# Weights of the output projection loaded during the recurrence's last norm, memory weights loaded a stage early, group norms on compact statistics, rotary sum in PSUM

**Trace summary.** One profiled execution on the slowest core, in us unless ns is written; L12 is line 12 of the kernel. 1 busy time (PEld: TensorE's weight loads), 2 busy tenths in 40 slices (PEclk: granted clock), 3 DMA queues, 4 the chain that ended last, 5 costly groups with the idle time before them and its releaser, 6 DMA issues. The chain is left out here.

```text
span 1823.5 us, 25428 instructions
## 1 busy us (share of the span) xinstructions
PE 1573.7 (86%) x10029; PEld 1197.4 (66%) x10030; DVE 968.0 (53%) x1434; ACT 560.6 (31%) x811; POOL 313.4 (17%) x239
## 2 busy tenths in 40 slices
PE   4999978789998499939959999999369999999987
PEld 3898756456664389817836567688257777777753
DVE  7099995534341755565512012345465558555847
ACT  4210132322234211122101022211145457545743
POOL 4354412500000200021246000022000000000011
PEclk9999989889998799969979999999669999999999
DMA  6211103000000000013247111022346759666985
GB/s 234 78 53 48 44 24 120 9 1 1 0 1 14 1 3 4 3 55 141 81 178 251 62 55 69 16 89 81 162 185 230 294 214 386 264 249 273 380 316 201
DMA packets 41390, 221.98 MB, mean 122 GB/s; under 512 B 6753, under 2 KB 9569, under 8 KB 32737
## 3 DMA queue, kind: packets, MB, share of 16 engines
q1 hardware_dynamic: 24464, 161.25, 23.3%
q0 software_dynamic: 9648, 33.75, 5.3%
q10 hardware_dynamic: 7200, 25.86, 3.6%
HBM read 183.10 MB, written 37.75 MB: 121 GB/s over the span
## 5 line engine op out<-in xcount | busy, mean ns | idle before, releaser
L2175 PE MATMUL ps<-ex_w_hi,ex_x_hi 128*128 128x512 f32 x352 | 140.5, 399 | 4.3 <-DVE ex_x_lo L2119 4.3
L2175 PE MATMUL ps<-ex_w_lo,ex_x_hi 128*128 128x512 f32 x352 | 140.2, 398 | 0.0
L2175 PE MATMUL ps<-ex_w_hi,ex_x_lo 128*128 128x512 f32 x352 | 140.1, 398 | 0.0
L442 PE MATMUL ps<-x_hi,w_hi 128*128 128x512 f32 x288 | 115.8, 402 | 0.0
L442 PE MATMUL ps<-x_lo,w_hi 128*128 128x512 f32 x288 | 114.1, 396 | 0.0
L442 PE MATMUL ps<-x_hi,w_lo 128*128 128x512 f32 x288 | 113.9, 396 | 0.0
L73 POOL TENSOR_TENSOR o_y<-o_z,o_gb 128x1024 f32<-128x1024 f32 x16 | 48.3, 3021 | 370.8 <-DVE o_z L67 370.8
L1759 PE MATMUL ps<-actT,xa_wq 128*128 128x512 f32 x256 | 110.5, 592 | 0.0
L280 DVE SCALAR_TENSOR_TENSOR head<-actT,conv_w,head 128x1024 f32<-128x1024 f32 x60 | 102.5, 1748 | 1.1
L1697 DVE COPY xa_qT<-ps 128x1024 f32<-128x1024 f32 x4 | 4.9, 1224 | 165.9 <-PE ps L1759 165.9
L1759 PEld LDWEIGHTS ps<-actT,xa_wq 128*128 128x128 f32 x256 | 48.6, 190 | 59.5 <-issue 59.3
(11 more groups left out here) (449 smaller groups left out, 3676.2 us busy)
## 6 DMA issues: line engine op xcount, KB each, us to landing
w_gate<-in_moe_wg SPq DMA_DIRECT2D x16, 2048.0 KB, 8.1
w_up<-in_moe_wu SPq DMA_DIRECT2D x16, 2048.0 KB, 10.6
w_down<-in_moe_wd SPq DMA_DIRECT2D x16, 2048.0 KB, 12.4
y_dram<-ex_y ACTq DMA_DIRECT2D x23, 512.0 KB, 10.8
w_raw<-in_w_t SPq DMA_DIRECT2D x22, 512.0 KB, 3.5
y_dram<-xa_zero_row POOLq DMA_DIRECT2D x17, 512.0 KB, 12.9
o_res<-x_dram SPq DMA_DIRECT2D x16, 512.0 KB, 3.3
x_dram<-o_y ACTq DMA_DIRECT2D x16, 512.0 KB, 3.0
```

Of the source, the lines that this page charges most:

```text
L442: mm = nc.tensor.matmul(ps[:, 2 * j + n, :], left[:, j, k, :], right[:, k, half], start=k == x == 0, stop=k == KT - 1 and x == 2)
L2175: mm = nc.tensor.matmul(ps[:, bank, :], left[:, k, :], right, start=k == z == 0, stop=k == KT - 1 and z == 2)
```

**Timings so far.**

- median of 3 runs: 1829.98 us (1828.91 to 1833.41)
- the profiled execution's own time: 1825.27 us
- its span in the profile: 1823.5 us
- mean granted clock of TensorE: 0.943
- busy: PE, PEld, DVE: 1573.7, 1197.4, 968.0 us
- busy: ACT, POOL: 560.6, 313.4 us
- HBM read, written: 183.10, 37.75 MB

**Reference program.**

```python
cols = x @ w_in[l]                                   # x = layer_norm(x, ...)
out_a = conv_mixer(a_val, a_gate, ...)               # 31 taps, then group_norm, silu
out_b, v_first = rwkv7_mixer(b_cols, ...)            # recurrence, then group_norm(o), (o + bonus) * g
out_c = gmlp_mixer(c_u, c_v, ...)
out_d = nsa_mixer(d_q, d_kc, d_vc, d_ks, d_vs, d_kw, d_vw, d_gate, ..., cos, sin)
mix = jnp.concatenate([out_a, out_b, out_c, out_d], axis=-1) @ w_out[l]
x = layer_norm(ALPHA * x + mix, ...)
x = layer_norm(ALPHA * x + mem_cross_attention(x, mem, wq, wk, wv, wo), ...)
x = layer_norm(ALPHA * x + moe_ffn(x, ...), ...)

def apply_rope(x, cos, sin):                         # q (4 heads), ks, kw
    x1, x2 = jnp.split(x, 2, axis=-1)
    return jnp.concatenate([x1 * cos - x2 * sin, x2 * cos + x1 * sin], axis=-1)
```

**Change tried.** The group norm (convolution and recurrence) computes the variance with the squares as the stationary operand: 16 matmuls give 2 columns each, 128 tokens x 32 values in all. One root and one reciprocal of 128 x 32 follow, and 32 matmuls with the identity spread the reciprocals back to 4 x 128x512 in PSUM. In the input stage the convolution's norm stands earlier in every engine's order.

```diff
 class GroupNorm:
     def variances(self, pe, mean64):
         for n in range(4):
             pe.wait_ge(self.sq_ready, n + 1)
-            self.nc.tensor.matmul(self.bank[n], mean64, self.sq[n], start=True, stop=True).then_inc(self.var_done, 1)
+            for cols, at in self.tiles(n):
+                mm = self.nc.tensor.matmul(self.var[:, at], self.sq[n][:, cols], mean64[:, 0:P:HD], start=True, stop=True)
+        mm.then_inc(self.var_done, 1)
+
+    def spread(self, pe, ident):
+        pe.wait_ge(self.inv_ready, 1)
+        for n in range(4):
+            for cols, at in self.tiles(n):
+                for h in range(2):
+                    mm = self.nc.tensor.matmul(self.bank[n][h * HD:(h + 1) * HD, cols],
+                                               self.inv[:, at.start + h:at.start + h + 1].to_broadcast([P, HD]), ident, start=True, stop=True)
+            mm.then_inc(self.spread_done, 1)
 
     def roots(self, act):
-        for n in range(4):
-            act.wait_ge(self.var_done, n + 1)
-            self.nc.scalar.activation(self.std[n], self.bank[n], ACT.Sqrt, bias=self.eps).then_inc(self.std_ready, 1)
+        act.wait_ge(self.var_done, 1)
+        self.nc.scalar.activation(self.std, self.var, ACT.Sqrt, bias=self.eps).then_inc(self.std_ready, 1)
...
+    def invert(self, dve):
+        dve.wait_ge(self.std_ready, 1)
+        self.nc.vector.reciprocal(self.inv, self.std).then_inc(self.inv_ready, 1)
+
+    def divide(self, dve, n):
+        dve.wait_ge(self.spread_done, n + 1)
+        return self.nc.vector.tensor_tensor(self.parts[n], self.parts[n], self.bank[n], ALU.mult)
...
 def stage_input: vector
+                if n == 2:
+                    norm.centre(dve, link)
                 if n == 6:
+                    norm.invert(dve)
                     measure_values()
...
             dve.sem_inc(shifted, 1)
+            for n in range(4):
+                norm.divide(dve, n).then_inc(conv_normed, 1)
...
             normalise_values()
-            norm.centre(dve, link)
-            for n in range(4):
-                norm.divide(dve, link, n).then_inc(conv_normed, 1)
...
 def stage_input: tensor
-            with pe.Fori(AFTER, AFTER + 4) as i:
+            with pe.Fori(AFTER, AFTER + 3) as i:
                 for j in range(2):
                     project_tile(i, j)
+            project_tile(AFTER + 3, 0)
             pe.wait_ge(conv_done, 1)
             pe.wait_ge(nat_kept, 1)
             norm.means(pe, M.mean64)
-            for j in range(2):
-                project_tile(AFTER + 4, j)
+            project_tile(AFTER + 3, 1)
             norm.variances(pe, M.mean64)
-            project_tile(AFTER + 5, 0)
+            project_tile(AFTER + 4, 0)
+            norm.spread(pe, M.ident)
+            project_tile(AFTER + 4, 1)
             pe.wait_ge(kk_sq, 1)
-            pe.wait_ge(norm.std_ready, 4)
+            pe.wait_ge(conv_normed, 4)
...
-            project_tile(AFTER + 5, 1)
+            project_tile(AFTER + 5, 0)
             pe.wait_ge(kk_norm, 1)
...
+            project_tile(AFTER + 5, 1)
             for j in range(2):
                 project_tile(AFTER + 6, j)
```

```diff
 def stage_nsa: tensor
             def rope(n):
-                v, half = chunks[n]
-                x, odd = src[v]
-                b, cols = 2 * (n % 2), slice(half * HALF, half * HALF + HALF)
-                if n >= 2:
-                    pe.wait_ge(rope_made, n - 1)
-                nc.tensor.matmul(ps[:, b, :], perm[:, odd, :], x[:, cols], start=True, stop=True)
-                nc.tensor.matmul(ps[:, b + 1, :], perm[:, 2 + odd, :], x[:, cols], start=True, stop=True).then_inc(rot_done, 1)
+                if n % 2 == 0:
+                    pe.wait_ge(xcs_made, n // 2 + 1)
+                if n >= 4:
+                    pe.wait_ge(rope_lo, n - 3)
+                    if q_chunks[n - 4]:
+                        pe.wait_ge(rope_q2, q_chunks[n - 4])
+                for x in range(2):
+                    mm = nc.tensor.matmul(ps[:, n % 4, :], perm[:, 2 * x + n % 2, :], xcs[:, n // 2 % 2, x, :], start=x == 0, stop=x == 1)
+                mm.then_inc(rot_done, 1)
 def stage_nsa: vector
-                nc.vector.tensor_tensor(t1[:, n % 2, :], ps[:, b + 1, :], cs[:, 1, cols], ALU.mult)
-                if n:
-                    dve.wait_ge(rope_sum, n)
-                nc.vector.tensor_tensor(t2[:, :], ps[:, b, :], cs[:, 0, cols], ALU.mult).then_inc(rope_made, 1)
+            def turn_by(u):
...
+                nc.vector.tensor_tensor(xcs[:, u % 2, 0, :], src[u % 3][:, cols], cs[:, 0, cols], ALU.mult)
+                nc.vector.tensor_tensor(xcs[:, u % 2, 1, :], src[u % 3][:, cols], cs[:, 1, cols], ALU.mult).then_inc(xcs_made, 1)
 def stage_nsa: gpsimd
-                nc.gpsimd.tensor_tensor(t1[:, r, :], t1[:, r, :], t2[:, :], ALU.add).then_inc(rope_sum, 1)
...
 def stage_nsa: scalar
+                    by_tile = ps[:, n % 4, :].rearrange("p (i q) -> p i q", q=P)
+                    nc.scalar.copy(q1[:, half * 4:half * 4 + 4, v - 2, :], by_tile).then_inc(rope_hi, 1)
+                    nc.scalar.copy(q2[0:HD, half * 4:half * 4 + 4, v - 2, :], by_tile[0:HD]).then_inc(rope_q2, 1)
```

```diff
 def stage_rwkv: last block
+            @block.sync
+            def _(sp):
+                sp.dma_start(w_out[:, :, :], A["w_out"]).then_inc(w_out_in, 16)
+                sp.wait_ge(w_out_in, 16)
...
                 for n in range(4):
-                    link(norm.divide(dve, link, n))
-                    nc.vector.tensor_scalar(out_part[n], out_part[n], vec[:, n // 2, 5:6], vec[:, n // 2, 6:7],
-                                            ALU.mult, ALU.add).then_inc(o_normed, 1)
...
+                    link(nc.vector.scalar_tensor_tensor(out=out_part[n], in0=out_part[n], scalar=vec[:, c, 5:6], in1=norm.bank[n],
+                                                        op0=ALU.mult, op1=ALU.mult))
+                    link(nc.vector.scalar_tensor_tensor(out=out_part[n], in0=out_part[n], scalar=vec[:, c, 6:7], in1=bonus[:, c, cols],
+                                                        op0=ALU.add, op1=ALU.add))
+                    nc.vector.tensor_tensor(out_part[n], out_part[n], gate[:, c, cols], ALU.mult)
 def stage_out
-            if not w_given:
-                for k in range(KT):
-                    if k >= RING:
-                        sp.wait_ge(w_split, k - RING + 1)
-                    sp.dma_start(w_raw[:, k % RING, :], w_dram[:, k, :]).then_inc(w_in[k % RING], 16)
...
+                if t == 1:
+                    for to, what, landed in ahead:
+                        sp.dma_start(to, what).then_inc(landed, 16)
 def stage_memory: sync
-            sp.dma_start(memT[:, :, :], A["memT"]).then_inc(mem_in, 16)
...
+            load_q_and_v(0)
...
-            load(0)
             with sp.Fori(1, NH) as h:
+                sp.wait_ge(k_done, h)
+                load(wk[:, :, :, :].rearrange("p c k n -> p (c k n)"), "xa_wk", wk_in, h)
                 sp.wait_ge(q_done, 2 * h)
                 sp.wait_ge(v_done, h)
-                load(h)
+                load_q_and_v(h)
 def build
+                w_out = actT
+                stage_rwkv(nc, A, sem, ps, M, actT, head, rest, w_out)
...
+            ahead = ((memT[:, :, :], A["memT"], mem_in), (wk[:, :, :, :].rearrange("p c k n -> p (c k n)"), A["xa_wk"][0], wk_in))
+            stage_out(nc, A, sem, ps, M, "o1_", head, A["ln1"], A["x_dram"], A["x1_dram"], actT, w_raw=w_out, ahead=ahead)
```

More of the change, by code:

```diff
@@ L76, with __init__, tiles @@
 class GroupNorm:
-    def __init__(self, nc, sem, name, parts, bank, sq, std, eps):
-        self.nc, self.parts, self.bank, self.sq, self.std, self.eps = nc, parts, bank, sq, std, eps
-        self.mean_done, self.sq_ready, self.var_done, self.std_ready = (sem(name + n) for n in ("mean", "sq", "var", "std"))
+    def __init__(self, nc, sem, name, parts, bank, sq, std, inv, eps):
+        self.nc, self.parts, self.bank, self.sq, self.std, self.inv, self.eps = nc, parts, bank, sq, std, inv, eps
+        self.var = bank[0][:, 0:4 * TT]
+        self.mean_done, self.sq_ready, self.var_done, self.std_ready, self.inv_ready, self.spread_done = (
+            sem(name + n) for n in ("mean", "sq", "var", "std", "inv", "spread"))
+    def tiles(self, n):
+        return [(slice(q * P, (q + 1) * P), slice(2 * (2 * (4 * (n % 2) + q) + n // 2), 2 * (2 * (4 * (n % 2) + q) + n // 2) + 2))
+                for q in range(4)]
     def means(self, pe, mean64):
@@ L150, in stage_input @@
         spare = actT[:, :, :].rearrange("p k t -> p (k t)")
-        sq, std = (spare[:, x * 4 * HALF:(x + 1) * 4 * HALF].rearrange("p (n c) -> p n c", n=4) for x in range(2))
+        sq = spare[:, 0:4 * HALF].rearrange("p (n c) -> p n c", n=4)
         gm_tmp = spare[:, 0:2 * T].rearrange("p (c t n) -> p c t n", c=2, n=P)
@@ L164, in stage_input @@
         norm = GroupNorm(nc, sem, "conv_", [head[:, CONV_V + n // 2, n % 2 * HALF:n % 2 * HALF + HALF] for n in range(4)],
```

(83 more changed lines are left out.)

83 lines of the change are left out of this document (23 added, 60 removed).

**Forecast.** It took TensorE's standstills at five places on the one path through the stage barriers as the bound: 7 + 10 + 9 + 6.5 + 10 = 42.5 us, less 2, giving 1789.5 us, range 1778 to 1801.

**Outcome.** Change in run time: -2.5%.

| | before | after |
|---|---|---|
| median of the runs | 1830.13 us (1828.91 to 1833.41, 4 runs) | 1784.87 us (1784.02 to 1785.35, 4 runs) |
| ratio | | 0.9752, 95% interval 0.9733 to 0.9771 |
| the profiled execution's own time | 1825.27 us | 1785.35 us |
| span in the profile | 1823.5 us | 1783.6 us |
| mean granted clock of TensorE | 0.943 | 0.952 |

The change takes 45.3 us by the medians and 39.9 us by the two profiled executions. The gap is in the kernel before: it ran at 1824.6 to 1826.3 us with a mean granted clock of 0.943 to 0.945 in some runs of this study and at 1828.9 to 1834.5 us in others (0.936 to 0.940 wherever the clock was recorded), so a median moves with the runs it holds.

What follows compares the result with a forecast made beforehand.

Steps and rivals of the forecast that it cites:

- the 2 us taken off: Deducted from the 42.5 us sum for small matmuls that cost more than counted and for loads that collide.
- Input stage: TensorE's 10.90 us gap before the variances closes, a wait of about 2 us comes at the means: 7 us gained.
- Rotations: Steps from 310.82 to 363.74: VectorE loses a third, GpSimd is out, remaining matmuls and hidden layer bound: 10 us gained.
- Recurrence's last norm: From 782.74 to 810.20: four reciprocals of 3.35 become one small one, end near 801.5, 4 MB load landed: 9 us.
- Start of the output projection: With weights already there, eight splits of 1.25 us after about 3 us set the start: 6.5 us gained.
- Memory attention: Of TensorE's 13.86 us before the first keys, some 3 us of barrier stay and the rest goes: 10 us gained.
- The way to the slower side: TensorE without rests gets its lower clock for some 100 us more work, adding 50 us, ending at 1840; slower: chance 0.03.

**Why the prediction was right, and which steps missed.**

The forecast was 1789.5 us in a range of 1778 to 1801; 1784.87 us was measured. The main cause is as forecast: TensorE stood at five places on the one path through the barriers between stages, and the stretches that hold them give 40.6 us; the others add -1.18, -0.03 and +1.91, which is within the play of stretches whose code is the same (up to 5.5 us), and makes the 39.9 us that the profiled executions differ by. The forecast's net sum was 40.5. That it comes so near is in part luck: two places gave less than forecast (by 2.3 and 1.5 us), three more (0.3, 1.1 and 0.4), and the 2 us taken off for small matmuls and colliding loads stand against some 5 that small matmuls cost in the input stage alone. What is missing to 45.3 is mostly in the median of the kernel before, which lies 4.9 us above its profiled execution.

- Input stage, forecast 7 us: the size was right (7.31), by errors that cancel. The forecast had TensorE's wait of 10.9 us go, a new wait of 2 us for the convolution come, and the spreading matmuls cost about what the variances save; that makes 8.9, and it counted 7 without saying why. The new wait did not come: the means started at 198.17 without one. In the kernel before, the wide variances behind the standstill took 5.56 us at a granted clock of 0.66 (245 to 252 us); at the full clock they take 3.60, in a kernel with a wide norm at the new place, and the compact ones 3.63. So closing the gap gave back 2.0 us more than its 10.9, compactness saved TensorE nothing, and the spreading's 3.71 us are all loss. A further 1.5 us went to a granted clock of 0.57 over the 4 us behind the small variances, where TensorE was busy throughout; one of six kernels with this code was granted 1.00 there and was that much faster over the stretch. 10.90 + 1.96 - 3.71 - 1.54 makes 7.6 us. The kernel with the norm early in the order but its arithmetic unchanged ended the stage 4.3 us before the changed one (2.5 to 5.7 us before the six kernels with the compact norm there) and took 1781.35 us. **The gain of this stage is the order alone; compactness takes back 2.5 to 5.7 us of it.** Sixteen matmuls with two moving columns cost TensorE as much as four with 512, because each fresh tile of squares has to be loaded as the stationary operand: the weight loads were busy 3.65 us of a window of 3.70. The Trainium skill, "TensorE: Matmul & The Clock Gate", section "LDWEIGHTS (loading the stationary operand)", gives the time of a load as its number of columns over 1.2, in ns, which is 107 for 128 columns; the trace agrees, with 32 loads in 3.63 us, 113 ns apart, at the full clock.
- Rotations, forecast 10 us, measured 7.74. The step that failed is that what is left of the matmuls and the hidden layer would be the bound. From the first rotation to the first row maximum it nearly was: TensorE stood 3.1 of 43.9 us, and its wait for VectorE before the first masks fell from 7.71 us to 1.48. Ahead of the first rotation it was not. The products with sine and cosine had moved in front of the matmuls, and with them the wait for their tables, 1 MB issued at the start of the stage; before, it lay under the first matmuls. TensorE started 8.5 us after the last copy of the input stage and not 3.7, and then ran its first chunks at half clock (0.50 granted from 302 to 308 us, 1.2 of 2.4 GHz), as it had in the kernel before (0.50 from 309 to 311). With the tables loaded at the end of the input stage the stretch fell from 52.39 to 49.12 us, 11.0 less than the 60.13 of the kernel before, and the kernel took 1780.82 us. With the old rotations put back it rose to 62.46, so against that trace the new rotations are worth 10.1 us and not 7.7; the old start alone differed by 1.9 us between the two.
- Recurrence's last norm, forecast 9 us, measured 7.49. The mechanism held: with the wide norm and GpSimd's last steps put back, and the load left where it is, the block took 29.81 us against 20.98 (1.3 of it because the means met a lower clock, 0.63 against 1.00). The term that was mis-sized is the way from the squares to the first product. After VectorE's last square it took 4.7 us (773.03 to 777.74) through the last four small variances, root, reciprocal and the first eight spreading matmuls. TensorE did both of its parts near half clock (0.53 granted from 772.5 to 779.5 us; the whole spreading took 5.63 us here and 3.71 in the input stage). The forecast's end near 801.5 leaves 3.9 us for this way. The twelve operations on the parts took 8.8 us against 8.4. Four reciprocals of 3.35 us beside products of 0.69 were what made the old chain long. The Trainium skill, "VectorE: DVE Perf Modes", section "First, the fixed hardware budget", says that a reciprocal runs in the same pipe as the other operations, as an iterative divide with a repeat count of 8. Here it took 4.9 times a product's time over the same 128x512; no run shows the repeats themselves.
- Start of the output projection, forecast 6.5 us, measured 7.63 to the last split. The splits follow at 1.15 us and not 1.25, and the first began 2.2 us after the first cast and not 3. With the weights loaded in the stage again the projection took 8.8 us more, of which 3.9 fell behind the splits, where the clock granted over eight microseconds was 0.57 against 1.00.
- Memory attention, forecast 10 us, measured 10.43; with the two loads put back it took 10.8 more.
- The 2 us taken off were for small matmuls that cost more than counted, which came and were larger (above), and for loads that collide. Collisions were not seen: the norm's block takes 20.98 us with the 4 MB load and without, the output projection 109.64 with the 2 MB and without.
- The way to the slower side, that TensorE without its rests would be granted the lower clock longer, was not taken. The mean grant rose from 0.943 to 0.952. The change did bring two new low stretches of a few microseconds, behind the small variances of each norm, where TensorE was busy for most or all of the time.

**What to carry to other kernels.**

Where stages are joined by barriers, look at the first and the last twenty microseconds of each: an engine's standstill there is worth nearly its full length (10.8 us for 10.8 of waiting for the memory's loads, 3.3 for 4.1 of waiting for the tables), a load moved under the stage before cost nothing in both places where it landed in time, and the half clock behind a standstill can add to it (5.56 us for variances that take 3.60). Ask of a cheaper form of arithmetic which engine pays for it: the same compact norm gave the time back where VectorE's reciprocals were on the path, and cost 2.5 to 5.7 us where TensorE was. And when the order of two operands' use is turned round, look up what the one that now comes first has to wait for.

**What the runs showed of the hardware.**

- A matmul with two moving columns costs as much as a quarter of one over 512 columns: 16 of them took 3.63 us, four of 128x512 took 3.60 (both float32, full clock).
- TensorE was granted half its clock while it was busy. Behind 32 weight loads 113 ns apart, for matmuls of two moving columns, it had 0.57 over four microseconds in the input stage, with no idle time before or in them. The clock fell there in five of six traces of this code, and behind the same small matmuls of the recurrence's norm in six of six (0.53 over seven microseconds of the changed kernel, 5.96 of them busy). In the three places where wide variances ran at the full clock, it stayed at 1.00 through them.
- At the start of sparse attention the granted clock was 0.50 from 300 to 308 us, and TensorE resumed at 304.79. With a standstill shorter by 4.1 us the same eight matmuls took 9.86 us in place of 9.01, so only 3.3 us were gained.
- Kernels with the same code from the first row maximum of sparse attention to the recurrence's norm took 417.8 to 423.3 us over it. That play of 5.5 us is as large as the steps of this study. The stretches at the ends and starts of stages (3 to 110 us) agreed within 0.5 us where their code was the same, with one exception of 1.9 us, and these resolve the steps.
